# All of h loaded during the experts' stage, and the last stage's powers taken two tiles at a time

**Profiler page.** How to read it: one execution, slowest core, us unless ns; L and a number is a source line. 1 busy time by engine, 2 the same in 40 slices (tenths; PEclk the granted TensorE clock), 3 DMA queues, 4 the chain that set the end, 5 groups by cost and what they waited for, 6 DMA issues and landing times. The chain is left out here.

```text
span 3257.7 us, 42325 instructions
## 1 busy us (share of the span) xinstructions
PE 2676.2 (82%) x13682; PEld 1279.1 (39%) x13683; DVE 1621.6 (50%) x3742; ACT 1073.4 (33%) x2015; POOL 776.1 (24%) x922
## 2 busy tenths in 40 slices
PE   7998986966965757777896788986999999999960
PEld 3444343333632334545574544443333333333320
DVE  1147477786966788888873434443111111111126
ACT  1123363565644579864573300110000000000002
POOL 1414031121340333223424300001121212121226
PEclk9999998987977879988998889997999999999985
DMA  6010101012441111100008745534887678787758
GB/s 214 25 55 30 58 13 57 14 41 64 126 132 63 33 31 41 34 27 14 17 14 244 230 125 195 174 114 151 301 287 274 223 264 297 266 299 262 261 186 342
DMA packets 242621, 455.96 MB, mean 140 GB/s; under 512 B 41356, under 2 KB 97150, under 8 KB 242478
## 3 DMA queue, kind: packets, MB, share of 16 engines
q1 hardware_dynamic: 198974, 334.44, 30.1%
q0 software_dynamic: 27872, 89.48, 8.9%
q10 hardware_dynamic: 15632, 30.29, 2.5%
HBM read 368.46 MB, written 85.65 MB: 139 GB/s over the span
## 5 line engine op out<-in xcount | busy, mean ns | idle before, releaser
L786 PE MATMUL pj_cm<-pj_xT,pj_w 128*64 128x512 f32 (+1 forms) x1216 | 397.3, 601 | 8.4 <-ACT pj_xst L684 5.8
L3104 DVE TENSOR_TENSOR ex_hid<-ex_sg,ex_pgu 128x256 f32<-128x256 f32 x83 | 35.0, 421 | 585.8 <-ACT ex_sg L3064 585.8
L3134 PE MATMUL ex_pgu<-pre_down_wgu,ex_xT 128*64 128x512 f32 x1312 | 293.5, 600 | 13.6 <-DVE ex_xT L3100 13.6
L3134 PE MATMUL ex_pgu<-ex_wgu,ex_xT 128*64 128x512 f32 x1344 | 297.7, 595 | 1.7 <-issue 1.0
L786 PEld LDWEIGHTS pj_cm<-pj_xT,pj_w 128*64 128x64 f32 (+1 forms) x1216 | 153.9, 164 | 244.2 <-issue 231.0
L2262 PE MATMUL ap_SB<-keep_kT,ap_qs 64*128 64x512 f32 (+3 forms) x640 | 166.4, 625 | 55.6 <-DVE ap_m L2188 46.6
L2274 PE MATMUL ap_TB<-keep_const,ap_L 128*128 128x128 f32 x1088 | 168.2, 297 | 44.0 <-ACT ap_PT L2010 41.2
L2010 ACT ACTIVATE ap_PT<-ap_TB 128x512 f32<-128x512 f32 (+3 forms) x320 | 154.4, 529 | 151.1 <-PE ap_TB L2274 150.3
L2285 PE MATMUL ap_OB<-ap_PT,keep_V 128*64 128x128 f32 x2176 | 151.1, 298 | 45.7 <-ACT ap_PT L2010 45.7
L3056 POOL DMA_INDIRECT ex_xg<-xn,ex_cur x168 | 161.0, 958 | 104.2 <-issue 104.2
L2274 PEld LDWEIGHTS ap_TB<-keep_const,ap_L 128*128 128x128 f32 x1088 | 125.3, 149 | 151.0 <-issue 61.3
(11 more groups left out here) (562 smaller groups left out, 4472.4 us busy)
## 6 DMA issues: line engine op xcount, KB each, us to landing
pre_down_wgu<-in_w_gate SPq DMA_DIRECT2D x16, 2048.0 KB, 9.7
pre_down_wgu<-in_w_up SPq DMA_DIRECT2D x16, 2048.0 KB, 15.0
pre_down_wd<-in_w_down SPq DMA_DIRECT2D x16, 2048.0 KB, 9.4
ex_wgu<-in_w_gate SPq DMA_DIRECT2D x16, 2048.0 KB, 9.5
ex_wgu<-in_w_up SPq DMA_DIRECT2D x16, 2048.0 KB, 14.9
ex_wd<-in_w_down SPq DMA_DIRECT2D x16, 2048.0 KB, 9.6
yslot<-ex_y ACTq DMA_DIRECT2D x166, 128.0 KB, 6.6
pj_x<-in_x_prompt SPq DMA_DIRECT2D x16, 512.0 KB, 4.9
```

What stands on the lines that cost most here:

```text
L786: mm = pe.matmul(cm[u % 2][cols * n:cols * n + cols, 0:width_], w[:, k, c0:c0 + cols], xT[:, k, 0:width_], start=(k == 0), stop=(k == KD - 1))
L3134: mm = pe.matmul(pgu[BR * t:BR * t + BR, :], xT[:, k, :, :], wgu[par][:, k, :, 256 * t:256 * t + 256], start=(k == 0), stop=(k == KD - 1))
```

**Starting point.**

- time, median of 3 (lowest to highest): 3262.61 us (3260.64 to 3263.89)
- span of the profiled execution: 3257.7 us
- mean granted TensorE clock: 0.911
- busy share of the span: PE, DVE, ACT, POOL: 82%, 50%, 33%, 24%
- VectorE's first `mix` in `combine` to the end of the span: 3167.44 to 3257.7 us

**Reference program.**

```python
def rmsnorm(x, w):
    xf = x.astype(jnp.float32)
    y = xf * lax.rsqrt(jnp.mean(xf * xf, axis=-1, keepdims=True) + EPS)
    return (y * w.astype(jnp.float32)).astype(x.dtype)
...
    h = h + jnp.concatenate([attn_out, ssd_out], axis=-1) @ w_out
    h = h + hier_moe(rmsnorm(h, norm2_w), w_rg, b_rg, w_re, b_re, w_gate, w_up, w_down)
...
    y_prompt = rmsnorm(h_p, norm_f_w)
    y_sample = rmsnorm(h_s, norm_f_w)
```

**Patch.**

`h` of all 17 tiles is loaded by the experts' stage: tiles 0 to 3 into the buffers of before, 4 to 11 into the output projection's weight buffer, behind the last expert's weights in SyncE's queue, and 12 to 16 into a gate/up weight buffer, after a wait for the last even expert's gate and up products. The norm's weight and the zero stores follow them. `combine` moves inside the scope that holds these buffers, and its own loads of `h` are gone. The gathers of tile t+4 wait for `mixed` of tile t. Means and powers are taken for two tiles in one instruction, and GpSimd's order is one power, then the gathers of two tiles. VectorE's and ScalarE's order is shifted to suit: a pair's mean comes right behind the first `mix` of the next pair, a pair's two scalings one pair later, and each store two tiles later than before.

```diff
--- before.py
+++ after.py
@@ -2974,8 +2974,17 @@
-def h_ring(keep, n):
-    return (keep["kT"], keep["kiT"])[n // 2][:, D * (n % 2):D * (n % 2) + D]
+def h_tile(keep, t):
+    if t < 4:
+        return (keep["kT"], keep["kiT"])[t // 2][:, D * (t % 2):D * (t % 2) + D]
+    if t < 4 + KD:
+        return keep["wo"][:, t - 4, :]
+    return keep["ew_gu"][:, t - 4 - KD].rearrange("p n f -> p (n f)")
+
+
+def load_h(sp, io, keep, t):
+    rows = P if t < TILES else DEC
+    sp.dma_start(h_tile(keep, t)[0:rows, :], io["h"][t * P:t * P + rows, :]).then_inc(keep["h_in"][t], 16)
 
 
 def final_norm(keep):
@@ -3033,8 +3042,12 @@
                     sp.wait_ge(sm["y_ok"], lo * 2)
                 load_down(sp, io, wd[e % 2], e, d_in[e % 2])
 
-            for t in range(4):
-                sp.dma_start(h_ring(keep, t)[:], io["h"][t * P:t * P + P, :]).then_inc(keep["h_in"][t], 16)
+            for t in range(4 + KD):
+                load_h(sp, io, keep, t)
+            lo = sp.value_load(keep["blocks"][0:1, NEXP - 1:NEXP], min_val=1, max_val=MAXBLK)
+            sp.wait_ge(sm["gu_ok"], lo * 2)
+            for t in range(4 + KD, TILES + 1):
+                load_h(sp, io, keep, t)
             sp.dma_start(final_norm(keep), io["norm_f_w"].unsqueeze(0).to_broadcast([P, D])).then_inc(keep["nf_in"], 16)
             n = sp.value_load(keep["blocks"][0:1, NEXP:NEXP + 1], min_val=1, max_val=MAXBLK)
             sp.wait_ge(sm["zero_ok"], 1)
@@ -3176,10 +3189,11 @@
 
     with Alloc(nc, "co") as a:
         NT, NB = TILES + 1, 4
+        PAIRED = (NT + 1) // 2
         ya, yb, o = (a.sb(n, [P, NB, D]) for n in ("ya", "yb", "o"))
         junk = a.sb("junk", [P, D])
         nf = final_norm(keep)
-        ssq, ms, rstd = (a.sb(n, [P, NB]) for n in ("ssq", "ms", "rstd"))
+        ssq, ms, rstd = (a.sb(n, [P, PAIRED, 2]) for n in ("ssq", "ms", "rstd"))
         mixed, sq_ok, ms_ok, pow_ok, o_ok = (a.sem(n) for n in ("mixed", "sq_ok", "ms_ok", "pow_ok", "o_ok"))
         h_in = keep["h_in"]
         y_in, st = ([a.sem(f"{n}{i}") for i in range(NB)] for n in ("y_in", "st"))
@@ -3188,34 +3202,27 @@
         def rows_of(t):
             return P if t < TILES else DEC
 
-        @block.sync
-        def _(sp):
-            def load(t):
-                rows = rows_of(t)
-                sp.dma_start(h_ring(keep, t % NB)[0:rows, :], io["h"][t * P:t * P + rows, :]).then_inc(h_in[t % NB], 16)
-
-            for t in range(NB, NT):
-                sp.wait_ge(o_ok, t - NB + 1)
-                load(t)
+        def tiles_of(p):
+            return range(2 * p, min(2 * p + 2, NT))
 
         @block.gpsimd
         def _(pool):
             def gather(t):
                 rows = rows_of(t)
+                if t >= NB:
+                    pool.wait_ge(mixed, t - NB + 1)
                 for k, dst in enumerate((ya, yb)):
                     pool.indirect_dma_start(dst[0:rows, t % NB, :], None, io["yslot"],
                                             bass.IndirectOffsetOnAxis(ap=keep["slot"][0:rows, 2 * t + k:2 * t + k + 1], axis=0)).then_inc(y_in[t % NB], 16)
 
             for t in range(NB):
                 gather(t)
-            for t in range(NT):
-                r, n = slice(0, rows_of(t)), t % NB
-                pool.wait_ge(ms_ok, t + 1)
-                if t >= NB:
-                    pool.wait_ge(o_ok, t - NB + 1)
-                pool.tensor_tensor(rstd[r, n:n + 1], ms[r, n:n + 1], keep["half"][r, 0:1], ALU.pow).then_inc(pow_ok, 1)
-                if t + NB < NT:
-                    gather(t + NB)
+            for p in range(PAIRED):
+                r, n = slice(0, rows_of(2 * p)), len(tiles_of(p))
+                pool.wait_ge(ms_ok, p + 1)
+                pool.tensor_tensor(rstd[r, p, 0:n], ms[r, p, 0:n], keep["half"][r, 0:n], ALU.pow).then_inc(pow_ok, 1)
+                for t in tiles_of(p + 2):
+                    gather(t)
 
         @block.scalar
         def _(s):
@@ -3226,16 +3233,14 @@
                 s.dma_start(dst, o[0:rows, t % NB, :]).then_inc(st[t % NB], 16)
 
             for t in range(NT):
-                r, n = slice(0, rows_of(t)), t % NB
+                r = slice(0, rows_of(t))
                 s.wait_ge(mixed, t + 1)
-                if t >= NB:
-                    s.wait_ge(ms_ok, t - NB + 1)
-                s.activation(junk[r, :], h_ring(keep, n)[r, :], ACT.Square, accum_out=ssq[r, n:n + 1]).then_inc(sq_ok, 1)
+                s.activation(junk[r, :], h_tile(keep, t)[r, :], ACT.Square, accum_out=ssq[r, t // 2, t % 2:t % 2 + 1]).then_inc(sq_ok, 1)
                 s.drain()
-                if t >= 2:
-                    store(t - 2)
-            store(NT - 2)
-            store(NT - 1)
+                if t >= 4:
+                    store(t - 4)
+            for t in range(NT - 4, NT):
+                store(t)
             for n in range(NB):
                 s.wait_ge(st[n], 16 * len(range(n, NT, NB)))
 
@@ -3245,34 +3250,40 @@
 
             def mix(t):
                 r, n = slice(0, rows_of(t)), t % NB
-                v.wait_ge(h_in[n], 16 * (t // NB + 1))
+                v.wait_ge(h_in[t], 16)
                 v.wait_ge(y_in[n], 32 * (t // NB + 1))
-                v.scalar_tensor_tensor(h_ring(keep, n)[r, :], ya[r, n, :], keep["gate"][r, t, 0:1], h_ring(keep, n)[r, :], ALU.mult, ALU.add)
-                v.drain()
-                v.scalar_tensor_tensor(h_ring(keep, n)[r, :], yb[r, n, :], keep["gate"][r, t, 1:2], h_ring(keep, n)[r, :], ALU.mult, ALU.add).then_inc(mixed, 1)
-
-            def mean(t):
-                r, n = slice(0, rows_of(t)), t % NB
-                v.wait_ge(sq_ok, t + 1)
-                if t >= NB:
-                    v.wait_ge(pow_ok, t - NB + 1)
-                v.tensor_scalar(ms[r, n:n + 1], ssq[r, n:n + 1], 1.0 / D, EPS, ALU.mult, ALU.add).then_inc(ms_ok, 1)
+                v.scalar_tensor_tensor(h_tile(keep, t)[r, :], ya[r, n, :], keep["gate"][r, t, 0:1], h_tile(keep, t)[r, :], ALU.mult, ALU.add)
+                v.drain()
+                v.scalar_tensor_tensor(h_tile(keep, t)[r, :], yb[r, n, :], keep["gate"][r, t, 1:2], h_tile(keep, t)[r, :], ALU.mult, ALU.add).then_inc(mixed, 1)
+
+            def mean(p):
+                r, n = slice(0, rows_of(2 * p)), len(tiles_of(p))
+                v.wait_ge(sq_ok, 2 * p + n)
+                v.tensor_scalar(ms[r, p, 0:n], ssq[r, p, 0:n], 1.0 / D, EPS, ALU.mult, ALU.add).then_inc(ms_ok, 1)
 
             def scale(t):
                 r, n = slice(0, rows_of(t)), t % NB
-                v.wait_ge(pow_ok, t + 1)
+                v.wait_ge(pow_ok, t // 2 + 1)
                 if t >= NB:
                     v.wait_ge(st[n], 16 * (t // NB))
-                v.scalar_tensor_tensor(o[r, n, :], h_ring(keep, n)[r, :], rstd[r, n:n + 1], nf[r, :], ALU.mult, ALU.mult).then_inc(o_ok, 1)
+                v.scalar_tensor_tensor(o[r, n, :], h_tile(keep, t)[r, :], rstd[r, t // 2, t % 2:t % 2 + 1], nf[r, :], ALU.mult, ALU.mult).then_inc(o_ok, 1)
 
             mix(0)
-            for t in range(NT):
-                if t + 1 < NT:
-                    mix(t + 1)
-                mean(t)
-                if t:
-                    scale(t - 1)
-            scale(NT - 1)
+            mix(1)
+            for p in range(PAIRED):
+                for i, t in enumerate(tiles_of(p + 1)):
+                    mix(t)
+                    if i == 0:
+                        mean(p)
+                    elif p:
+                        scale(2 * p - 2)
+                if p + 1 == PAIRED:
+                    mean(p)
+                for t in tiles_of(p - 1) if p else ():
+                    if t != 2 * p - 2 or len(tiles_of(p + 1)) < 2:
+                        scale(t)
+            for t in tiles_of(PAIRED - 1):
+                scale(t)
 
 
 SCRATCH = {
@@ -3292,7 +3303,6 @@
 STEPS = {"project": project, "ssd_prompt": ssd_prompt, "ssd_sample": ssd_sample, "score_sample": score_sample, "attend_prompt": attend_prompt,
          "attend_sample": attend_sample, "mix_out": mix_out, "experts": experts, "combine": combine}
 EARLY = ("project", "ssd_prompt", "ssd_sample", "score_sample", "attend_prompt")
-LAST = ("combine",)
 STAGES = ["project", "ssd_prompt", "ssd_sample", "score_sample", "attend_prompt", "attend_sample", "mix_out", "experts", "combine"]
 
 
@@ -3318,7 +3328,7 @@
         for n in ("rr_ok", "rr_st", "r_in", "scaled", "ost_ok", "nf_in"):
             keep[n] = a.sem(n)
         keep["att_st"] = [a.sem(f"att_st{n}") for n in range(2)]
-        keep["h_in"] = [a.sem(f"h_in{n}") for n in range(4)]
+        keep["h_in"] = [a.sem(f"h_in{n}") for n in range(TILES + 1)]
         keep["const_in"] = a.sem("const_in")
         keep["raw_in"], keep["smp_st"] = a.sem("raw_in"), a.sem("smp_st")
         keep["kid_in"] = [a.sem(f"kid_in{b}") for b in range(DEC_B)]
@@ -3371,11 +3381,8 @@
                 with Alloc(nc, "pre_down") as d:
                     keep["ew_gu"], keep["ew_d"] = d.sb("wgu", [P, KD, 2, DE]), d.sb("wd", [P, DE // P, D])
```

(5 more changed lines are left out.)

**Outcome.** The kernel needs nearly the same time, 0.41% more.

The changed kernel took 3276.24 us (median of six executions, 3265.38 to 3281.18) against 3261.62 us (six, 3258.85 to 3265.07): ratio 1.0041, 95% interval 1.0029 to 1.0052. It is 0.4% slower, and its executions spread over 16 us where those of before spread over 6. The profiled execution is the shortest of the six (3265.38 us, span 3263.6), so this profile shows 5.9 us of the loss; a longer execution follows with the experiments.

A forecast was written before the change was run, and what follows sets the result against it. The prediction took a serial two-tile loop through GpSimd's power and gathers as the bound: loop +3.8, stores +2.5, end scalings +2.5, experts' stage +1.5, small last gather -1, sum +9.3 us, so 3272 us, range 3254 to 3284.

The forecast's parts named there:

- Loads of `h`: Last stage: with a quarter of a tile's bytes taken out, VectorE's waits for `h`, 5.6 us, go.
- The loop: Last stage, `mix` of one even tile to the next: at least 11.18 us a pair, +3.8 us; stores +2.5 us.
- The end: After the last `mix`: five scalings left instead of three, 1.27 us each, +2.5 us.
- The experts' stage: Experts' stage: 6.5 MB more of `h` moves the zero stores later and may delay gathers, +1.5 us.
- The other side: Tile 4 to 16: landing bound by bytes alone shrinks, some 47.5 us, time about 3249 us; faster given 0.18.

**Why the prediction was right.**

The change was forecast to make the kernel slower by 9.3 us; it made it slower by 14.6 (3261.62 to 3276.24 us), and by 7.6 and 11.2 us when both were measured again. The main cause is the one named: the new order on GpSimd ties a pair's gathers to a power that comes only behind the first addition of the next pair, and that closes a loop of two tiles, from VectorE's addition (`mix`) of one even tile to that of the next. With the gathers asked for ahead of the power, and nothing else altered, the kernel took 3243.67 us, 0.5% faster than before and 22.6 us faster than the changed kernel beside it (3266.25); from the addition of tile 4 to that of tile 16 it took 48.1 us instead of 66.3 or more.

**Loads of `h`.** The forecast took them for a gain inside the stage that is not collected. Right: VectorE's waits for `h`, 15.3 us, went, and its waits for gathers behind the first rose from 4.9 to 27.0 us. Moving `h` alone, with the old order, took 3249.94 us against 3258.70, a gain of 8.8 us; the pairing on top of it cost 16.3 (3249.94 to 3266.25). The DMA engines moved 336 GB/s in the last stage before and 245 after: the transfers were no longer the limit, the requests for them came late.

**The loop.** At least 11.18 us a turn (a pair of tiles) was forecast, 69.6 us for six turns with the stores. Two profiled executions had 66.3 and 67.2 us, another 85.6. The mechanism was right and the term was mis-sized, because it was taken for one number: the turn was priced with the long power of the kernel before, 1.53 us, and one landing. In the short turns, 10.3 to 13.0 us, the power takes 0.72 us, mostly since VectorE still waits for the pair's second tile; in the long ones, 14.6 to 15.5 us, power and gathers run beside VectorE's additions and scalings, and the addition comes 8.4 us after the second gather's start instead of 5.6. The forecast also priced the wait for a pair's first tile alone: in each of the two shorter executions at least two of the six turns were held up by the second tile instead. Which kind of turn an execution runs was not foreseen. The execution with long turns was 18.1 us longer than the shortest profiled one, all of it in the loop; that the rest of the spread of 16 to 29 us has the same source is likely but not shown, since only three executions were profiled.

That the power's place beside VectorE's work starts the long turns is supported, not isolated: with a wait that lets the power begin before VectorE's next addition, the first power fell from 1.69 to 0.73 us, the median from 3274.19 to 3265.72, and none of twelve executions was above 3271 us where seven of 24 had been above 3278. A long first power is not enough for it, since the shortest execution had one too (1.69 us). Of the 2.7 us by which gather and landing are longer in a long turn, 1.1 is the gather's own instruction (2.02 us instead of 0.95); why the rest is longer was not tried. The next tile's gathers and two stores are in flight beside it.

**The long power.** In the execution of 3283.5 us a power begun at 3215.37, behind an addition of 1.28 us begun at 3215.20, ended at 3217.05, 0.57 us after that addition; alone a power takes 0.72. The Trainium skill, page "SBUF — State Buffer", section "Who interferes with whom", says that a VectorE instruction with two SBUF inputs contends with a GpSimd instruction that reads SBUF, and that the order of issue decides which of the two blocks. The trace agrees with that for this addition. It shows no such effect the other way: VectorE's next addition, also with two SBUF inputs, began at 3216.55, while the power still ran, and took its usual 1.28 us.

**The end.** Five scalings behind the last addition instead of three were priced at 2.5 us; from the last tile's addition to the end it took 13.88 us instead of 10.31, so 3.6.

**The experts' stage.** A cost of 1.5 us was forecast for 6.5 MB more traffic (the loads moved are 6.4 MB). None shows: from the last weights' request to the first addition took 75.0 us instead of 76.6, and 74.2 to 75.5 us in the five other profiled executions with `h` moved; of the kernel before there is one profile. One gather delayed 2.9 us was replaced by two of 2.7 and 1.3.

**The other side.** Some 47.5 us for tile 4 to 16 was named for transfers bound by bytes. The kernel with the gathers ahead of the power had 48.1 us, but by VectorE's work, 7.6 us a pair, and 2.4 us of waits.

In the shortest execution the parts add up to the span's 5.9 us: 1.6 less in the experts' stage, 0.9 more to tile 4, 3.0 more to tile 16, 3.6 more at the end. In the execution with long turns the span is 24.0 us longer than before. That the forecast of 9.3 us lies among the measured 7.6 to 14.6 is in part luck: it stands between two kinds of execution that it did not tell apart, and counts a cost in the experts' stage that did not come.

**What to carry to other kernels.**

When requests for transfers stand behind computed results in one engine's order, follow the loop from a buffer's release through that order to the next use, and count how many tiles it spans: batching two results halves an overhead and can shorten that distance. Put the request first if its buffer is free; here this one swap was worth 22.6 us (3266.25 to 3243.67, measured together). Price a loop that waits once a turn at both ends of its steps' times, since its executions may settle in either.

**What the runs showed of the hardware.**

A GpSimd power on 128x2 elements took 0.71 us with VectorE idle, 0.73 when it began 0.01 us ahead of a VectorE addition, and 1.7 us when such an addition had begun just before it; a gather's instruction on GpSimd took 0.94 us and up to 2.0 us beside VectorE. A wait added to VectorE, which let the power begin first, went with a lower median, 3265.72 us against 3274.19.

A count that GpSimd raises by an instruction of its own does not say that the gather ahead of it has begun: VectorE, waiting for it, started its addition 0.44 us before that gather's start (3182.93 against 3183.37).
